# Alternating two value heads' 32x32 blocks between neighbouring column groups in the levels of a triangular inverse

**Trace summary.** The page is one execution under the profiler, slowest core; times in us unless marked ns, Lnnn a source line. Parts: engine busy times, 40 slices in busy tenths (PEclk is TensorE's granted clock), DMA queues, the critical chain, the costliest instruction groups (busy, mean ns, idle before and its releaser), DMA issues.

```text
span 2494.7 us, 59247 instructions
## 1 busy us (share of the span) xinstructions
PE 2376.9 (95%) x25852; PEld 1972.1 (79%) x25852; DVE 1114.8 (45%) x2329; ACT 1137.4 (46%) x2042; POOL 1175.4 (47%) x641
## 2 busy tenths in 40 slices
PE   6789999999999978999999999999999999998997
PEld 1467777777777866788888888888888888888997
DVE  1143443433440036655555555555555555553323
ACT  3333323333342247554564456544654466444443
POOL 3133333333335544356645664466446654663454
PEclk9899999999999989999999999999999999999998
DMA  9645545555544221233223232333233322226553
GB/s 401 260 158 215 215 186 205 179 196 196 188 184 145 91 93 45 96 110 103 96 85 111 97 108 78 104 103 111 70 103 103 111 87 94 101 88 230 195 185 118
DMA packets 99346, 352.14 MB, mean 141 GB/s; under 512 B 10768, under 2 KB 15248, under 8 KB 96784
## 3 DMA queue, kind: packets, MB, share of 16 engines
q1 hardware_dynamic: 99088, 348.36, 39.7%
HBM read 336.13 MB, written 12.19 MB: 140 GB/s over the span
## 4 chain that ended last, share of the span: by engine, by line
PE 65%; POOL 16%; DVE 6%; ACT 5%; issue 5%; DMA 3%; POOLq 0%; SPq 0%; DVEq 0%; ACTq 0%
PE bank L631 8%; PE bank L633 8%; PE bank L632 8%; POOL wl L432 7%; PE bank L903 5%; PE bank L798 4%; PE bank L799 4%; PE bank L800 4%; POOL scratch L2287 3%; PE bank L594 3%; POOL scratch L2308 3%; PE bank L1024 2%; PE bank L1026 2%; PE bank L1025 2%; DVE scratch L1912 2%
## 5 line engine op out<-in xcount | busy, mean ns | idle before, releaser
L432 POOL TENSOR_TENSOR wl<-raw,wh 128x1024 fp32r<-128x1024 f32 x215 | 519.3, 2425 | 653.0 <-ACT wh L427 652.9
L798 PE MATMUL bank<-hh,wh 128*128 128x512 f32 (+1 forms) x1040 | 409.4, 394 | 22.6 <-DVE hl L1728 16.9
L631 PE MATMUL bank<-hh,wh 128*128 128x512 f32 x960 | 386.4, 403 | 20.1 <-POOL wl L360 20.1
L800 PE MATMUL bank<-hh,wl 128*128 128x512 f32 (+1 forms) x1040 | 382.3, 368 | 0.9 <-issue 0.9
L799 PE MATMUL bank<-hl,wh 128*128 128x512 f32 (+1 forms) x1040 | 381.9, 367 | 0.4 <-issue 0.3
L633 PE MATMUL bank<-hh,wl 128*128 128x512 f32 x960 | 377.1, 393 | 0.0
L632 PE MATMUL bank<-hl,wh 128*128 128x512 f32 x960 | 376.8, 393 | 0.0
L360 POOL TENSOR_TENSOR wl<-raw,wh 128x1024 fp32r<-128x1024 f32 x82 | 200.6, 2458 | 369.4 <-ACT wh L355 369.3
L427 ACT ACTIVATE wh<-raw 128x1024 fp32r<-128x1024 f32 x232 | 245.0, 1058 | 277.6 <-PE bank L840 121.5
L798 PEld LDWEIGHTS bank<-hh,wh 128*128 128x128 f32 x1040 | 198.1, 190 | 59.7 <-issue 13.5
L631 PEld LDWEIGHTS bank<-hh,wh 128*128 128x128 f32 x960 | 182.4, 190 | 69.6 <-POOL wl L360 20.2
(11 more groups left out here) (282 smaller groups left out, 4428.6 us busy)
## 6 DMA issues: line engine op xcount, KB each, us to landing
raw<-w_in SPq DMA_DIRECT2D x256, 512.0 KB, 3.5
raw<-w_ada SPq DMA_DIRECT2D x104, 512.0 KB, 5.5
raw<-w_out SPq DMA_DIRECT2D x84, 512.0 KB, 3.7
scratch<-w_ada SPq DMA_DIRECT2D x56, 512.0 KB, 5.4
scratch<-keep_g SPq DMA_DIRECT2D x15, 1024.0 KB, 5.6
scratch<-w_in SPq DMA_DIRECT2D x26, 512.0 KB, 6.9
raw<-w_gate SPq DMA_DIRECT2D x22, 512.0 KB, 4.1
scratch<-xT SPq DMA_DIRECT2D x2, 4096.0 KB, 12.9
```

The source lines that it names most:

```text
L432: eng.tensor_tensor(buffers(s)[1], raw[:, s % RAW, :], buffers(s)[0].bitcast(F32), ALU.subtract)\
L631: pe.matmul(ps, w[:, k * P:(k + 1) * P], hhv[:, kk, :], start=first and k == 0, stop=False)
L798: pe.matmul(ps, w[:, k * P:(k + 1) * P], hhv[:, kk, t0:t1], start=first and k == k0, stop=False)
L800: done = pe.matmul(ps, r[:, k * P:(k + 1) * P], hhv[:, kk, t0:t1], start=False, stop=last and k == k1 - 1)
```

**Starting point.**

| what | value |
|---|---|
| time, median of 3 runs | 2496.47 us (2495.47 to 2497.8) |
| profiled execution, span | 2494.7 us |
| TensorE matmul busy | 2376.9 us, 95% |
| DVE busy | 1114.8 us, 45% |
| ACT busy | 1137.4 us, 46% |
| GpSimd busy | 1175.4 us, 47% |
| mean granted TensorE clock | 0.983 |
| products of `base` (L903) | 10240 instructions, 143.9 us busy |

**Task.**

```python
kb = k * beta[..., None]
lmat = jnp.where(strict, jnp.einsum('nbhid,nbhjd->nbhij', kb, k) * decay, 0.0)
tmat = lmat + jnp.eye(DN_CHUNK, dtype=F32)
rhs = jnp.concatenate([v * beta[..., None], kb * jnp.exp(gc)[..., None]], axis=-1)
sol = lax.linalg.triangular_solve(tmat, rhs, left_side=True, lower=True, unit_diagonal=True)
...
def step(s, xs):
    attn_n, u_n, w_n, qg_n, kd_n, gl_n = xs
    v_new = u_n - jnp.einsum('bhcd,bhde->bhce', w_n, s)
    o = jnp.einsum('bhcd,bhde->bhce', qg_n, s) + jnp.einsum('bhij,bhje->bhie', attn_n, v_new)
    s = s * gl_n + jnp.einsum('bhcd,bhce->bhde', kd_n, v_new)
    return s, o
```

**Patch.** The two halves of a level become the two value heads: g is now v, and q = 2t + d counts the eight matrices of one value head. From level 1 on, the products of the second value head write to the neighbouring column group (b ^ 1), each time swapping the blocks' places, which four levels bring back. In levels 1 to 3 the two heads' groups of four products are sent out alternately, after waits for both halves; each bank still has one signal, at its last product. Levels 0 and 4 keep one half behind the other. All that reads or writes these tiles is reindexed.

```diff
+        def near(b, q0, q1):
+            return DU[b * B:(b + 1) * B, :, 1, :].rearrange("p (v q) n -> p q v n", v=2)[:, q0:q1, :, :]
...
-        UTm = UT.rearrange("p (t d v n) -> p t d v n", d=2, v=2, n=B)
+        UTm = UT.rearrange("p (v t d n) -> p t d v n", t=NT, d=2, n=B)
...
+            def block_products(g, q, l):
+                s0, s1 = (1 if l == 0 else 0), (1 if l == 4 else 2)
+                for b in range(4):
+                    rows = slice(b * B, (b + 1) * B)
+                    c = b ^ 1 if g and l else b
+                    done = pe.matmul(base_bank[g][c * B:(c + 1) * B, q, s0:s1, :], ZC[rows, 8 * g + q, :],
+                                     DU[rows, 8 * g + q, s0:s1, :], start=True, stop=True)
+                return done
...
-                    for m in range(8):
-                        k = 8 * g + m
-                        for b in range(4):
-                            bs = slice(b * B, (b + 1) * B)
-                            done = pe.matmul(base_bank[g][bs, m, s0:s1, :], ZC[bs, k, :], DU[bs, k, s0:s1, :],
-                                             start=True, stop=True)
+                    for q in range(8):
+                        done = block_products(g, q, l)
                     done.then_inc(sem("base_made"), 1)
 
+            def base_pairs(i, l):
+                pe.wait_ge(sem("zc_ready"), 10 * i + 2 * l + 2)
+                pe.wait_ge(sem("du_ready"), 8 * i + 2 * l)
+                for q in range(8):
+                    for g in range(2):
+                        done = block_products(g, q, l)
+                        if q == 7:
+                            done.then_inc(sem("base_made"), 1)
...
-                base(i, 1)
+                base_pairs(i, 1)
...
-                base(i, 2)
+                base_pairs(i, 2)
...
-                base(i, 3)
+                base_pairs(i, 3)
...
-                for b in range(4):
-                    bs = slice(b * B, (b + 1) * B)
-                    eye = ident[bs, bs].rearrange("p (o n) -> p o n", o=1).to_broadcast([B, m, B])
-                    pch.link(pool.tensor_tensor(DU[bs, 0:m, 1, :], eye, blocks(CTb[h % 2], b, 0, m), ALU.subtract))
+                for b in range(4):
+                    pch.link(pool.tensor_tensor(near(b, 0, n), eye_blocks(b, n), blocks(CTb[h % 2], b, 0, n), ALU.subtract))
```

More of the change, by code:

```diff
@@ L295, in each_v, with blocks, eye_blocks @@
             return ap.rearrange("p (d o n) -> p d o n", o=1, n=P).to_broadcast([P, 2, 2, P])
-        def blocks(ap, b, m0, m1):
-            return ap[b * B:(b + 1) * B, :].rearrange("p (m n) -> p m n", n=P)[:, m0:m1, b * B:(b + 1) * B]
-        UTm = UT.rearrange("p (t d v n) -> p t d v n", d=2, v=2, n=B)
+        def blocks(ap, b, q0, q1):
+            bs = slice(b * B, (b + 1) * B)
+            return ap[bs, :].rearrange("p (q v n) -> p q v n", v=2, n=P)[:, q0:q1, :, bs]
+        def near(b, q0, q1):
+            return DU[b * B:(b + 1) * B, :, 1, :].rearrange("p (v q) n -> p q v n", v=2)[:, q0:q1, :, :]
+        def eye_blocks(b, n):
+            bs = slice(b * B, (b + 1) * B)
+            return ident[bs, bs].rearrange("p (q v n) -> p q v n", q=1, v=1).to_broadcast([B, n, 2, B])
+        UTm = UT.rearrange("p (v t d n) -> p t d v n", t=NT, d=2, n=B)
         PAIRS = [(0, 0), (0, 1), (1, 0), (1, 1)]
@@ L324, in build, with half_of, level0_mask @@
         base_bank = [pb[2 + g][:, :].rearrange("p (m s n) -> p m s n", s=2, n=B) for g in range(2)]
+        def half_of(v, t0, s):
+            m0 = 8 * v + 2 * t0
+            return DU[:, m0:m0 + 4, s, :].rearrange("p (t d) n -> p t d n", d=2)
+        def level0_mask(nt):
+            return smc("level0").rearrange("p (o d v n) -> p o d v n", o=1, d=2, v=2)[:, :, :, 0, :].to_broadcast([P, nt, 2, B])
         block = ctx.enter_context(nc.Block())
@@ L887, in turn_y @@
                 done.then_inc(sem("y_turned"), 1)
+            def block_products(g, q, l):
[6 more added lines that the diff above has]
+                return done
             def base(i, l, g0=0, g1=2):
                 for g in range(g0, g1):
-                    pe.wait_ge(sem("zc_ready"), 10 * i + 2 * l + (g if i or l else 1) + 1)
+                    pe.wait_ge(sem("zc_ready"), 10 * i + 2 * l + g + 1)
                     if l == 0:
@@ L897, in base @@
                         pe.wait_ge(sem("du_ready"), 8 * i + 2 * (l - 1) + g + 1)
-                    s0, s1 = (1 if l == 0 else 0), (1 if l == 4 else 2)
-                    for m in range(8):
-                        k = 8 * g + m
-                        for b in range(4):
-                            bs = slice(b * B, (b + 1) * B)
-                            done = pe.matmul(base_bank[g][bs, m, s0:s1, :], ZC[bs, k, :], DU[bs, k, s0:s1, :],
-                                             start=True, stop=True)
-                    done.then_inc(sem("base_made"), 1)
+                    for q in range(8):
+                        done = block_products(g, q, l)
+                    done.then_inc(sem("base_made"), 1)
+            def base_pairs(i, l):
[6 more added lines that the diff above has]
+                            done.then_inc(sem("base_made"), 1)
             def join_w5(i):
-                for g in range(2):
-                    pe.wait_ge(sem("ut_made"), 12 * i + 10 + g + 1)
+                for v in range(2):
+                    pe.wait_ge(sem("ut_made"), 12 * i + 10 + v + 1)
                     pe.wait_ge(sem("c_ready"), 4 * i + 2)
@@ L913, in join_w5 @@
                         pe.wait_ge(sem("u0_half"), 1)
-                    if g == 0:
+                    if v == 0:
                         if i:
@@ L920, in join_w5 @@
                             pe.wait_ge(sem("q_conv"), i + 2)
[L921 to L927, removed]
+                    for t in range(NT):
+                        for dr, half in PAIRS:
+                            f, l = first(dr, half), last(dr, half)
+                            done = pe.matmul(small_bank(pb[5])[l * B:(l + 1) * B, t, v, :],
+                                             CT(i, t)[f * B:(f + 1) * B, (2 * dr + v) * P + l * B:(2 * dr + v) * P + (l + 1) * B],
+                                             UTm[f * B:(f + 1) * B, t, dr, v, :], start=True, stop=True)
                 done.then_inc(sem("w5_made"), 1)
@@ L1560, in spread @@
                     for b in range(4):
-                        last = act.activation(blocks(PFall, b, 8 * g, 8 * g + 8),
+                        last = act.activation(blocks(PFall, b, 0, 8)[:, :, g, :],
                                               base_bank[g][b * B:(b + 1) * B, :, 0, :], ACT.Copy)
@@ L1967, in _ @@
             STRICT = mk[:, 4 * P:6 * P].rearrange("p (d n) -> p d n", n=P)
-            SMALL = mk[:, 6 * P:].rearrange("p (l o u n) -> p l o u n", o=1, u=4, n=B)
+            SMALL = mk[:, 6 * P:].rearrange("p (l o d v n) -> p l o d v n", o=1, d=2, v=2, n=B)
             TRI = smc("tri").rearrange("p (d n) -> p d n", n=P)
@@ L2048, in turned, with masked @@
                 return UT[:, 2 * g * P:2 * (g + 1) * P].rearrange("p (m n) -> p m n", n=B)
[L2050 to L2055, removed]
+            def masked(h, l, g):
+                dve.wait_ge(sem("ut_made"), 12 * h + 2 * l + g + 1)
+                dve.tensor_tensor(ZC[:, 8 * g:8 * g + 8, :].rearrange("p (t d) n -> p t d n", d=2),
+                                  turned(g).rearrange("p (t d) n -> p t d n", d=2),
+                                  SMALL[:, l, :, :, 0, :].to_broadcast([P, NT, 2, B]), ALU.mult)\
                    .then_inc(sem("zc_ready"), 1)
             def turn_first(h, g):
-                if h == 0:
-                    dve.wait_ge(sem("u0_half" if g else "u0_ready"), 1)
-                elif g == 0:
+                if g == 0:
                     dve.wait_ge(sem("u0_ready"), h + 1)
@@ L2066, in turn_first @@
                         dve.wait_ge(sem("ga_ready"), h)
+                    else:
+                        dve.wait_ge(sem("u0_half"), 1)
                 dve.transpose(turned(g), DU[:, 8 * g:8 * g + 8, 1, :]).then_inc(sem("ut_made"), 1)
-                masked(h, 0, 1 - g if h == 0 else g, g)
+                masked(h, 0, g)
             def turn_level(i, l):
@@ L2075, in turn_level @@
                 for g in range(2):
-                    masked(i, l, g, g)
+                    masked(i, l, g)
             def turn_inverse(i):
@@ L2165, in _ @@
             for b in range(4):
-                bs = slice(b * B, (b + 1) * B)
[L2167 to L2172, removed]
+                ch.link(dve.tensor_tensor(near(b, 4, 8), eye_blocks(b, 4), blocks(CTb[0], b, 4, 8), ALU.subtract))
+            for v in range(2):
+                done = dve.tensor_tensor(half_of(v, 2, 0), half_of(v, 2, 1), level0_mask(2), ALU.mult)
+            done.then_inc(sem("u0_half"), 1)
+            turn_first(0, 0)
             turn_first(0, 1)
-            turn_first(0, 0)
             conv_v(0, 0, pb[6], 0, 5)
@@ L2279, in _ @@
```

(18 more changed lines are left out.)

**Estimate beforehand.** The prediction took TensorE, busy for 95% of the span, to bound the kernel: 20.6 us from faster wide levels less 8 us for slower GpSimd subtractions, about 13 us gained, giving 2483 us, between 2470 and 2501.

**Outcome.** About level: a run takes 0.2% less time than it did.

The changed kernel takes 2490.97 us (median of 11 runs, 2488.49 to 2492.3), against 2497.14 us for the kernel before in the same runs: a ratio of 0.998, 95% interval 0.9971 to 0.9988. That is faster by 0.2%, about 6 us. The profiled executions differ by 5.6 us (2494.7 to 2489.1).

What follows compares the result with a forecast made beforehand.

Steps and rivals of the forecast that it cites:

- The pace of the products: TensorE's wide inverse levels: alternating eight blocks saves 0.43 us a level, three levels a head, 16 heads, together 20.6 us.
- the pace of issue: TensorE's 32-column products: 11 to 12 ns each was read as the fastest that products can be sent out.
- The strongest way to the other side: TensorE's array: row or column group sets the pace, nothing gained, GpSimd's 10 us leave 2507 us; slower had chance 0.15.
- Both halves end sooner and the slack of about 2 us covers that: Level inputs: losing DVE's early start on the first half costs nothing, as operands lie ready about 2 us ahead.
- GpSimd's 8 to 10 us: GpSimd's first inverse: four three-dimensional subtractions add 0.7 us in each of 15 heads, 10 us in all, 8 counted.

**Why the prediction was wrong in size.**

The main cause of the small gain: the faster levels save 25 us of TensorE time, and about 20 us of it turned into a new wait for ACT. In 14 of the 16 key heads TensorE stops 1.40 us ahead of level 3 of the inverse, 21.3 us over all 16. With ACT's work unchanged in amount but ordered so that the level copies and the next weight piece come first, the changed kernel took 2465.94 us, and the old products in the same order took 2491.06 us. The change made 6 us in its own order and 25 us in that one; the order by itself was worth some 4 us on the old products.

- **Forecast faster, by about 13 us, 2483 us in 2470 to 2501.** The direction held, but the gain of 6 us was less than half of the one forecast. That the time, 2490.97 us, lies in the range is luck: the 8 us that the forecast took off for a slower GpSimd, which did not come, stood in for a part of the 20 us that went into the wait for ACT, which it had at nothing.
- **The pace of the products: right in mechanism.** The prediction said that the same 32x32 block of the array, wanted again after four products, sets the pace of the 64-column levels, and that alternating eight blocks brings them to the pace of the 32-column ones. It put a level at 0.43 us less, from 1.99 and 1.56 us. Measured was 1.99 to 1.48 us, 0.51 us less, or 24.5 us in 48 levels instead of 20.6. The single starts bear the mechanism out: bursts of four products before and of eight after, with the same 56 ns between the early bursts. They also show that 11 to 12 ns is not the pace of issue, as the prediction read it: within a burst the starts are 7 ns apart. With the second head left in its own column group, alternation and waits kept, the level took 1.99 us again. With the neighbouring groups but without alternation it took 1.9 us. The Trainium skill says in "TensorEngine Tiling (Array Packing)", section "Key Properties", that different tiles can run weight loads and matmuls in parallel. The trace agrees for eight tiles, two in each row group and each column group: on average 10.0 ns from start to start against 14.0 ns with four.
- **The strongest way to the other side: fell with it.** It said that a row group or column group sets the pace, whatever block is used, for 2507 us. Both orders want a row group again after four products, and a column group comes again after four products before and after three or five with the change. The pace still changed.
- **"Both halves end sooner and the slack of about 2 us covers that": the step that failed.** The slack was read at level 2, where DVE's masks end 2.12 us before TensorE comes, and taken for all levels. At level 3 the last input is ACT's copy of level 2, and there was almost no slack. Before the change the two copies ran from 1517.08 to 1518.15 us, the first until 1517.66, and TensorE started on the first half at 1517.81, 0.15 us after it. The second copy was hidden only because the second half came later. The change takes this away twice: it asks for both copies at the start, and it brings TensorE there 1.0 us earlier, having saved 0.5 us in each of two levels. ACT gained almost nothing meanwhile: its copies of level 2 end 10.43 us after level 1's start, where it was 10.49, since it works without a gap from the level 1 copies (1508.65 us) through a rounding, eight Relus and two table loads to the level 2 copies (1515.95 us). That the alternation has a price of its own shows where the levels stay slow: with the alternation and the one wait, but the second head in its own column group, TensorE waited 0.85 us at level 3 in most heads, and the kernel took 2505.12 us, 8 us more than before the change. In the changed kernel level 3 starts 10.57 us after level 1 where it was 10.15, which loses 1.02 + 0.42 = 1.44 us of the head's 1.53. A middle head keeps about 0.1 us.
- **GpSimd's 8 to 10 us: a cost that did not exist.** The prediction charged 0.17 us to each of the four subtractions in GpSimd's first inverse because they write in three dimensions, by the row of a mask that has three and takes 1.29 us. They took 1100 ns on average against 1101 before, and TensorE's wait for the split behind them stayed at 0.7 us a head. So three dimensions alone do not make such an instruction longer; which property of the mask does was not tested.
- **Where the measured 5.6 us of the two profiles arose.** Level 1 of the second head starts 0.92 us earlier (1097.76 to 1096.84 us), that of the fifteenth 2.50 us (2162.79 to 2160.29), and level 4 of the last head 5.85 us (2259.23 to 2253.38). The last step comes with TensorE pauses of no known releaser in the last head in both kernels, the longest of 4.13 us before and 2.63 us after, so how much of it belongs to the change stays open. From the second to the fifteenth head the change gains 1.58 us, about 0.12 us a head.

The wait for ACT was also not a single spot. With only the copies moved ahead in ACT's queue, the wait before level 3 all but vanished (0.9 us in all), but the time was 2488.61 us. The next weight piece was then rounded behind the exponentials, and TensorE waited 1.2 us for it. The limit was ACT's serial stretch of some 15 us between the output's squares and that rounding, and only when all of it was ordered by need did the 25 us appear.

**What to carry to other kernels.**

When an engine with 95% busy time gets faster in one stage, look up for each of its later waits when the input was ready, not only for one of them: a copy that ended 0.15 us before its use turned a gain of 1.53 us a head into 0.1. Merging two half waits into one takes away overlap that no row of idle time shows before. And if a wait disappears without the time following, look for the next place where the same engine's queue is met: two moves in ACT's order gave 25 us together (some 4 of them came with the old products too), where the first alone gave 2.

**What was not expected of the hardware.**

- Products on 32x32 blocks with 64 moving columns went out in bursts of as many as there were different blocks in turn, 7 ns apart, with 56 ns from burst to burst: all through the level with four blocks, in the first four bursts with eight (the first gap is 80 ns). Over a level that made 14.0 ns from start to start over four blocks and 10.0 ns over eight. With 32 columns four products took 32 ns for most of a level; narrow products over eight alternating blocks were not tried.
- Writing in three dimensions instead of two cost GpSimd nothing for 512 elements a partition (1101 to 1100 ns).
- The order of ACT's queue alone moved the kernel before by 8 us up (2504.61 us, copies ahead of the Relus) or 4 us down (2491.06 us, the weight piece ahead of the exponentials too), though ACT is busy for only 46% of the span.
